# A two-layer convolution and pooling trunk on eight cores: another order and another feed for its beginning

**Profile.** One profiled execution on the slowest core, in us unless ns is written; L12 is line 12 of the kernel. 1 busy time (PEld: TensorE's weight loads), 2 busy tenths in 40 slices (PEclk: granted clock), 3 DMA queues, 4 the chain that ended last, 5 costly groups with the idle time before them and its releaser, 6 DMA issues.

```text
span 536.6 us, 10145 instructions; the slowest of 8 cores (534.3 to 536.6 us)
## 1 busy us (share of the span) xinstructions
PE 493.6 (92%) x2760; PEld 271.1 (51%) x2760; DVE 344.3 (64%) x520; ACT 279.7 (52%) x517; POOL 191.7 (36%) x290
## 2 busy tenths in 40 slices
PE   2569999799999999999999999999999999999880
PEld 0225555455555555555555555555555555555440
DVE  0354665842796758666766877676567758674467
ACT  3362345454755754656375665637464754643550
POOL 3311231211641642244155127315411643252073
PEclk9988999999999999999999999999999999999995
DMA  7999991000000000006946404000200210020033
GB/s 215 183 170 222 186 262 52 1 1 1 2 1 2 1 1 2 1 2 101 169 85 120 79 2 76 4 2 37 83 2 0 81 50 1 8 90 34 0 129 128
DMA packets 11127, 34.68 MB, mean 65 GB/s; under 512 B 1216, under 2 KB 6720, under 8 KB 9664
## 3 DMA queue, kind: packets, MB, share of 16 engines
q0 software_dynamic: 3728, 17.04, 19.0%
q1 hardware_dynamic: 7344, 16.98, 9.4%
HBM read 42.67 MB, written 8.39 MB: 95 GB/s over the span
## 4 chain that ended last, share of the span: by engine, by line
PE 85%; DVE 5%; issue 4%; ACT 3%; DMA 1%; DVEq 0%; ACTq 0%; SPq 0%
PE bank L373 58%; PE bank L416 21%; PE bank L388 3%; PE bank L424 3%; DVE s L571 2%; PE bank L406 1%; DMA x_sb<-xT 1%; DVE xs L525 1%; DVE ob L607 1%; ACT c L487 1%; DVE pb L578 1%; DVE c L547 0%; ACT L451 0%; ACT sqp L444 0%; ACT pn L451 0%
## 5 line engine op out<-in xcount | busy, mean ns | idle before, releaser
L373 PE MATMUL bank<-xs,win 128*128 128x416 bf16 (+2 forms) x1920 | 358.3, 340 | 9.6 <-DVE xs L525 9.3
L373 PEld LDWEIGHTS bank<-xs,win 128*128 128x128 bf16 x1920 | 188.6, 98 | 160.8 <-issue 16.2
L416 PE MATMUL bank<-y,wout 128*128 128x416 bf16 (+2 forms) x640 | 124.7, 340 | 1.0 <-DVE y L599 1.0
L669 POOL TENSOR_TENSOR y<-c,sz 128x416 bf16<-128x416 f32 (+2 forms) x40 | 46.5, 1162 | 183.5 <-DVE c L554 158.0
L678 POOL TENSOR_TENSOR x_sb<-x_sb,ob 128x416 f32<-128x416 f32 (+2 forms) x76 | 93.0, 1239 | 48.7 <-DVE ob L607 48.4
L482 ACT ACTIVATE sz<-bank 128x416 f32<-128x416 f32 (+2 forms) x80 | 41.1, 514 | 131.2 <-PE bank L373 130.2
L547 DVE SCALAR_TENSOR_TENSOR c<-ch,par_sb,c 128x416 f32<-128x416 f32 (+2 forms) x80 | 52.2, 652 | 70.0 <-ACT c L487 65.8
L416 PEld LDWEIGHTS bank<-y,wout 128*128 128x128 bf16 x640 | 62.9, 99 | 50.1 <-issue 3.2
L525 DVE SCALAR_TENSOR_TENSOR xs<-x_sb,par_sb,pn 128x416 bf16<-128x416 f32 (+1 forms) x80 | 62.9, 825 | 18.1 <-ACT pn L454 18.1
L495 ACT ACTIVATE ob<-bank 128x416 f32<-128x416 f32 (+2 forms) x80 | 40.7, 509 | 50.9 <-PE bank L416 50.2
L607 DVE SCALAR_TENSOR_TENSOR ob<-ob,par_sb,bl 128x416 f32<-128x416 f32 (+2 forms) x80 | 59.5, 778 | 11.1 <-ACT bl L509 11.1
(11 more groups left out here) (33 smaller groups left out, 244.2 us busy)
## 6 DMA issues: line engine op xcount, KB each, us to landing
x_sb<-xT SPq DMA_DIRECT2D x10, 832.0 KB, 14.8
win<-w_in POOLq DMA_DIRECT2D x7, 1024.0 KB, 13.9
oT<-x_sb SPq DMA_DIRECT2D x32, 208.0 KB, 2.0
wout<-w_out POOLq DMA_DIRECT2D x4, 1024.0 KB, 31.0
win<-w_in POOLq DMA_DIRECT2D x7, 512.0 KB, 17.5
win<-w_in POOLq DMA_DIRECT2D x6, 256.0 KB, 12.6
oT<-x_sb SPq DMA_DIRECT2D x8, 192.0 KB, 1.9
wpool<-w_pool POOLq DMA_DIRECT2D x1, 256.0 KB, 15.9
```

The lines of the kernel that those rows point to most:

```text
L373: mm = e.matmul(b[:, f:W], lhsT=win_sb[j][:, q, k, :], rhs=xs_of(l, i)[:, k, f:], start=(k == 0), stop=(k == KC - 1))
L416: mm = e.matmul(bank[:, fo:W], lhsT=wout_sb[:, b, k, :], rhs=y_of(l, i)[:, k, fo:], start=(k == 0), stop=(k == KC - 1))
L669: e.tensor_tensor(out=y_of(l, i)[:, b, fo:], in0=c_sb[n % 2][:, fo:], in1=sz_sb[z % 3][:, fo:], op=ALU.mult).then_inc(ya_done, 1)
```

**Starting point.**

- time, median of 3 runs: 537.82 us (537.41 to 538.4)
- profiled execution: 538.22 us; span of the slowest core 536.6 us (cores 534.3 to 536.6)
- TensorE (PE) busy: 493.6 us, 92% of the span, 2760 matmuls
- VectorE (DVE) busy: 344.3 us, 64%
- ScalarE (ACT) busy: 279.7 us, 52%
- GpSimd (POOL) busy: 191.7 us, 36%
- mean granted TensorE clock: 0.976 to 0.984
- chain that ended last: PE 85%, DVE 5%, issue 4%, ACT 3%, DMA 1%
- matmul waits in the chain's biggest line (L373): 9.6 us idle before it, 9.3 us of that put down to DVE xs

**Reference program.**

```python
D_MODEL, BATCH, SEQ, DEPTH = 1024, 2, 8192, 2      # all float32
A = P = 512; POOL_WINDOWS = (2, 4, 8, 16)          # four pool groups of 128 channels

def rmsnorm(x, g):
    return x * lax.rsqrt(jnp.mean(x * x, axis=-1, keepdims=True) + 1e-6) * g

for l in range(DEPTH):
    hn = rmsnorm(x, pre_norm[l])
    proj = hn @ w_in[l]                            # 1024 -> 3072
    b_a, c_a, h_a, z_a, u_b, z_b = split(proj)     # six times 512
    y_a = b_a * causal_depthwise_conv3(c_a * h_a, conv_w[l], conv_b[l])
    y_a = y_a * jax.nn.silu(z_a)
    # trailing mean over 2, 4, 8 or 16 tokens minus identity, 128x128 map per group, scale
    y_b = multiscale_pool(u_b, w_pool[l], pool_scale[l]) * jax.nn.silu(z_b)
    x = x + rmsnorm(concat(y_a, y_b) @ w_out[l], post_norm[l])
```

**Patch.** The first four blocks run in the order (j, i) = (0,0), (1,0), (0,1), (1,1), and tile 1 is normalised inside block (1,0). x of tiles 0 and 1 comes in quarters instead of halves; x of tile 1 is issued only once the third sixth of weight block 0 has landed, and the parameters ride between the two tiles. Weight block 1 comes in six parts, like block 0, and the weights wait for the first quarter of x. The odd squares of tiles 0 and 1 go to VectorE. Extra matmuls of 128 columns on the ones matrix, whose results nobody reads, are issued at the start and behind the four PO stages of tile 0. ScalarE runs one tiny Square before x is there. In the first block the matmuls of AC and AH alternate over k. Where no output projection came before, BP stands behind AZ instead of AH.

```diff
@@ -57,12 +57,16 @@
 
 
         close = finishing.pop(0) if finishing else {}
+        follows_out = bool(unsummed)
         put(("AC", l, j, i), *pre.get(0, ()))
-        put(("AH", l, j, i), *pooled)
-        pooled.clear()
+        put(("AH", l, j, i))
+        if follows_out:
+            put(*pooled)
+            pooled.clear()
         put_sums(0)
         put(*close.get(1, ()), *pre.get(1, ()))
-        put(("AZ", l, j, i), ("UH", l, j, i), *close.get(2, ()), *pre.get(2, ()))
+        put(("AZ", l, j, i), *pooled, ("UH", l, j, i), *close.get(2, ()), *pre.get(2, ()))
+        pooled.clear()
         put(*oms[:early])
         unsummed.extend(oms[:early])
         put_sums(2)
@@ -109,16 +113,20 @@
     put(("PF", 0, 0, 0), *[("XS", 0, k, 0) for k in range(KC)])
     put(("LW", 0, 0, 0), ("LW", 0, 1, 0), ("LW", 0, 2, 0), ("LW", 0, 3, 0), ("LO", 0, 0, 0), ("LO", 0, 1, 0))
     second = {
-        1: [("PQ", 0, 0, 1), ("PQ", 0, 1, 1)],
-        2: [("PO", 0, 0, 1), ("PO", 0, 1, 1), ("PQ", 0, 2, 1), ("PQ", 0, 3, 1)],
-        3: [("PO", 0, 2, 1), ("PO", 0, 3, 1), ("PF", 0, 0, 1)],
-        4: [("XS", 0, k, 1) for k in range(KC)],
+        2: [("PQ", 0, 0, 1), ("PQ", 0, 1, 1)],
+        3: [("PO", 0, 0, 1), ("PO", 0, 1, 1), ("PQ", 0, 2, 1), ("PQ", 0, 3, 1)],
+        4: [("PO", 0, 2, 1), ("PO", 0, 3, 1), ("PF", 0, 0, 1)] + [("XS", 0, k, 1) for k in range(KC)],
     }
     third = norm_of(0, 2)
     out = out_of(0, 0)
-    for j in range(NJ):
-        block(0, j, 0, [], second if j == 0 else third[2 * j - 4] if j > 1 else {})
-        block(0, j, 1, out[0:2] if j == NJ - 1 else [], third[2 * j - 3] if j > 1 else {})
+    block(0, 0, 0, [], {})
+    block(0, 1, 0, [], second)
+    block(0, 0, 1, [], {})
+    block(0, 1, 1, [], {})
+    block(0, 2, 0, [], third[0])
+    block(0, 2, 1, [], third[1])
+    block(0, 3, 0, [], third[2])
+    block(0, 3, 1, out[0:2], third[3])
     tiles = [(l, i) for l in range(DEPTH) for i in range(NT)]
     for n in range(2, len(tiles)):
         l, i = tiles[n]
@@ -168,6 +176,10 @@
 
         return s[1] == DEPTH - 1 and s[3] == NT - 1 and s[2] % 2 == 1
 
+    def square_on_dve(l, k, i):
+
+        return l == 0 and i < 2 and k % 2 == 1
+
     nA = count("AC")
     nB = count("BU")
     nSilu = count("AZ", "BU")
@@ -178,6 +190,9 @@
     nSM = count("SM")
     nOR = count("OR")
     nOX = count("OX")
+    squares = [(l, k, i) for _, l, _, i in nPN for k in range(KC)]
+    nSqD = {q: n + 1 for n, q in enumerate(q for q in squares if square_on_dve(*q))}
+    nSqA = {q: n + 1 for n, q in enumerate(q for q in squares if not square_on_dve(*q))}
     silus = list(nSilu)
     pools = list(nB)
     nXP = {s: n + 1 for n, s in enumerate(s for s in nOX if not on_dve(s))}
@@ -214,6 +229,7 @@
         par_sb = sb("par_sb", [128, NPAR], F32)
         ones_sb = sb("ones", [128, 128], BF16)
         corr_sb = sb("corr", [128, 16], F32)
+        warm_sb = sb("warm", [128, 1], F32)
         c_sb = [sb(f"c{i}", [128, W], F32) for i in range(2)]
         ch_sb = [sb(f"ch{i}", [128, CH + W], F32) for i in range(2)]
         ccarry_sb = sb("ccarry", [128, NJ, CH], F32)
@@ -230,8 +246,8 @@
         banks = [es.enter_context(nc.psum_tensor(f"bank{i}", [128, 512], F32)) for i in range(8)]
         post_bank, pre_bank = banks[6], banks[7]
 
-        d_x = [[sem(f"d_x{i}{h}") for h in range(2)] for i in range(NT)]
-        d_w0 = [sem(f"d_w0{q}") for q in range(6)]
+        d_x = [[sem(f"d_x{i}{h}") for h in range(4 if i < 2 else 2)] for i in range(NT)]
+        d_w0 = [[sem(f"d_w0{j}{q}") for q in range(6)] for j in range(2)]
         d_wa = [sem(f"d_wa{j}") for j in range(NJ)]
         d_wb = [sem(f"d_wb{j}") for j in range(NJ)]
         d_wout = [sem(f"d_wout{h}") for h in range(2)]
@@ -249,6 +265,7 @@
         ob_copied = sem("ob_copied")
         sq_done = sem("sq_done")
         sqp_done = sem("sqp_done")
+        sqp_done_dve = sem("sqp_done_dve")
         pre_ln = sem("pre_ln")
         pre_rstd = sem("pre_rstd")
         post_ln = sem("post_ln")
@@ -324,15 +341,18 @@
         with nc.Block() as block:
             @block.sync
             def _(e):
-                e.dma_start(out=par_sb[:], in_=par[:, :]).then_inc(d_par, 16)
                 for i in range(NT):
+                    if i == 1:
+                        e.dma_start(out=par_sb[:], in_=par[:, :]).then_inc(d_par, 16)
+                        e.wait_ge(d_w0[0][Q_Z], 16)
                     if i == 2:
-                        e.wait_ge(d_wb[1], 16)
+                        e.wait_ge(d_w0[1][Q_ZB], 16)
                     if i == 3:
                         e.wait_ge(d_wb[3], 16)
-                    for h in range(2):
-                        e.dma_start(out=x_sb[:, i, 4 * h:4 * h + 4, :],
-                                    in_=xT[i, :, 4 * h:4 * h + 4, :]).then_inc(d_x[i][h], 16)
+                    r = KC // len(d_x[i])
+                    for h, landed in enumerate(d_x[i]):
+                        e.dma_start(out=x_sb[:, i, r * h:r * h + r, :],
+                                    in_=xT[i, :, r * h:r * h + r, :]).then_inc(landed, 16)
                 n = 0
                 for s in plan:
                     kind, l, m, i = s
@@ -355,12 +375,12 @@
                     return bank_of(s)
 
                 def weights(l, j, q):
-                    if l == 0 and j == 0:
-                        e.wait_ge(d_w0[q], 16)
+                    if l == 0 and j < 2:
+                        e.wait_ge(d_w0[j][q], 16)
                     elif q == Q_C:
-                        e.wait_ge(d_wa[j], 16 * (l + (j > 0)))
+                        e.wait_ge(d_wa[j], 16 * (l + (j > 1)))
                     elif q == Q_U:
-                        e.wait_ge(d_wb[j], 16 * (l + (j > 0)))
+                        e.wait_ge(d_wb[j], 16 * (l + (j > 1)))
 
                 def project(s, q):
                     l, j, i = s[1:]
@@ -374,7 +394,13 @@
                                       start=(k == 0), stop=(k == KC - 1))
                     mm.then_inc(group_done, 1)
 
+                def stay_warm(n):
+
+                    for _ in range(n):
+                        e.matmul(banks[5][:, 0:128], lhsT=ones_sb[:], rhs=ones_sb[:], start=True, stop=True)
+
                 e.wait_ge(ones_set, 1)
+                stay_warm(16)
                 for s in plan:
                     kind, l, b, i = s
                     fi, fo = first_in(l, i), first_out(l, i)
@@ -384,12 +410,27 @@
                             e.wait_ge(pre_ln, t - 1)
                         for k in (2 * b, 2 * b + 1):
                             n = KC * (t - 1) + k + 1
-                            e.wait_ge(sqp_done, n)
+                            if square_on_dve(l, k, i):
+                                e.wait_ge(sqp_done_dve, nSqD[(l, k, i)])
+                            else:
+                                e.wait_ge(sqp_done, nSqA[(l, k, i)])
                             e.matmul(pre_bank[:, fi:W], lhsT=ones_sb[:], rhs=sqp_sb[n % 4][:, fi:], start=(k == 0),
                                      stop=(k == KC - 1)).then_inc(sqp_summed, 1)
+                        if (l, i) == (0, 0):
+                            stay_warm(10 if b < 3 else 20)
+                    elif s == ("AC", 0, 0, 0):
+                        weights(0, 0, Q_C)
+                        weights(0, 0, Q_H)
+                        for k in range(KC):
+                            e.wait_ge(xs_done, k + 1)
+                            for g, q in ((s, Q_C), (("AH", 0, 0, 0), Q_H)):
+                                mm = e.matmul(bank_of(g)[:, 0:W], lhsT=win_sb[0][:, q, k, :], rhs=xs_of(0, 0)[:, k, :],
+                                              start=(k == 0), stop=(k == KC - 1))
+                                if k == KC - 1:
+                                    mm.then_inc(group_done, 1)
                     elif kind == "AC":
                         project(s, Q_C)
-                    elif kind == "AH":
+                    elif kind == "AH" and s != ("AH", 0, 0, 0):
                         project(s, Q_H)
                     elif kind == "AZ":
                         project(s, Q_Z)
@@ -426,7 +467,8 @@
 
             @block.scalar
             def _(e):
-                e.wait_ge(d_par, 16)
+                e.wait_ge(ones_set, 1)
+                e.activation(out=warm_sb[:], in_=ones_sb[:, 0:1], func=AF.Square)
                 for s in plan:
                     kind, l, b, i = s
                     fi, fo = first_in(l, i), first_out(l, i)
@@ -434,10 +476,12 @@
                     if kind == "PQ":
                         t = nPN[("PF", l, 0, i)]
                         if l == 0:
-                            e.wait_ge(d_x[i][b // 2], 16)
+                            e.wait_ge(d_x[i][b * len(d_x[i]) // 4], 16)
                         else:
                             e.wait_ge(x_added, nXP[("OX", 0, 2 * b + 1, i)])
                         for k in (2 * b, 2 * b + 1):
```

(32 more changed lines are left out.)

**Forecast.** TensorE was taken to bound the run, incoming DMA its first 36 us. An 11 us gain and perhaps 1.4 us at BP, against 1 to 3 us of costs, were summed as 537.8 - 10 = 527.8 us, range 524.5 to 532.5 us.

**Outcome.** The kernel now needs 1.2% more time.

The changed kernel takes 544.64 us (median of 4 runs, 543.8 to 545.37) against 538.11 us of the kernel before on the same chip: 6.5 us more, ratio 1.0122, 95% interval 1.0103 to 1.0141. I had forecast 527.8 us.

What follows compares the result with a forecast made beforehand.

Steps and rivals of the forecast that it cites:

- The first projection starts at 14.5 to 15 us: Start of the kernel: with x of tile 1 held back, the first weights should be there when XS begins, 14.5 to 15 us.
- Six of the eight first blocks are left at 38.5 us instead of 49.6 us: First eight blocks: with x of both tiles and two weight blocks landed near 36 us, this point comes 11 us earlier.
- Tile 1 is normalised by then: First blocks: tile 1 is normalised by the time weight block 1's last sixth lands, part of the 11 us gain.
- 1 to 3 us for starved groups and a slower clock: Counted against the gain: 1 to 3 us for starved groups, a slower clock after them and uneven sharing between queues.
- BP behind AZ takes 1.4 us off the wait for pb: BP's new place: eight matmuls, perhaps 1.4 us, come off the 2.8 us wait for pb.
- Uneven sharing between the queues: DMA queues at the beginning: a cost set against the gain, named together with the 1 to 3 us, without its own size.
- the strongest way to the other side: Slower case: tile 1 normalised near 50 us, third weight block slips, TensorE idles twice more at lower clock; 540 us, slower 0.03.

**Why the prediction was wrong.**

The measured outcome, 6.5 us slower (538.11 to 544.64 us), was lost at two places of the beginning and nowhere behind them. The larger loss, 3.8 us on the median core, comes from tile 1's norm: in the new order the sums of its squares wait for squares that stand in VectorE's list behind the work of block (1,0), which itself waits for weights, so its XS (the write of the normalised tile) begins at 46 to 49 us instead of 34 to 36 us. With these squares alone moved back to ScalarE, the end of AH in block (3,1) falls back from 100.9 to 96.7 us, beside 97.1 us before, and the whole kernel becomes some 4.3 us faster. The second loss, 3.3 us, is the stretch behind it, where BP behind AZ makes the output projection wait for y: 1.9 us of it come at full clock (16.2 us instead of 14.25 us, with BP moved alone), the rest is TensorE at the lower clock.

Each row of the table is one kernel: the range over its cores of the start of XS of tile 1, the median end of AH of block (3,1) and the range of the distance from there to the next BP (where BP stands behind AZ, the 1.41 us of AZ are taken out), and the time over the kernel before. A star marks four cores of another chip, where the last column is a difference of spans.

| kernel | XS of tile 1, us | AH of (3,1) ends, us | to the next BP, us | over before, us |
|---|---|---|---|---|
| before | 33.7 to 35.7 | 97.1 | 14.2 to 14.3 | 0 |
| changed | 46.2 to 49.1 | 100.9 | 17.5 to 17.7 | 6.5 |
| changed, tile 1's squares on ScalarE * | 44.0 to 44.6 | 96.7 | 17.2 to 17.7 | 2.7 |
| changed, old order, norm places and feed * | 35.6 to 37.3 | 97.5 | 17.6 to 17.7 | 3.1 |
| changed, BP back behind AH * | 44.6 to 46.3 | 98.9 | 15.7 to 15.9 | 3.2 |
| changed, tile 1's norm earlier * | 44.3 to 45.8 | 97.8 | 16.0 to 18.9 | 3.9 |
| changed, norm earlier and BP back | 43.9 to 45.0 | 98.0 | 15.6 to 15.9 | 2.7 |
| changed, all squares on ScalarE, BP back, no extra matmuls | 44.0 to 46.5 | 98.0 | 14.2 to 15.9 | 3.1 |
| changed, old order, norm places and feed, BP back | 36.0 to 37.1 | 97.9 | 14.2 to 15.9 | 1.7 |
| before, BP behind AZ | 34.1 to 35.7 | 96.4 | 16.2 to 17.9 | 1.7 |

The parts do not add up one by one. With BP at its old place the new order and its feed cost some 1.5 us (1.7 to 3.2 us); with BP behind AZ they cost some 3.4 us (3.1 us to 6.5 us). Moving the squares or restoring the order takes all or nearly all of the first loss away, and putting BP back takes half of it: it is at its full size where late weights in block (1,0), y written before the squares, and the squares on VectorE meet. That BP's write of y is the link between the two is read from VectorE's order (y at 39.15 us, the squares at 39.70 us) and from the wait for squares, which shrank from 2.24 us to at most 1.3 us with BP back.

- **The first projection starts at 14.5 to 15 us, because holding x of tile 1 back lets the first weights in.** Held, a little late: it started at 15.39 us instead of 20.30 us, and the first weights landed at 13.9 us instead of 20.1 us; the alternation also needs the second sixth, which landed at 15.2 us. The idle time before it was indeed a DMA's although the profile named VectorE.
- **Six of the eight first blocks are left at 38.5 us instead of 49.6 us, 11 us less.** This is the step that failed. Block (0,1) began at 49.84 us, so two blocks were done no earlier than before. The transfers were not far off: x of tile 1 had landed at 32.8 us and the last sixth of weight block 1 at 39.4 us, where I had 36. What I left out is that TensorE takes its work in the order of the list. Block (1,0) now needs each weight as it lands (a wait of 4.48 us at 28.31 us, another at 34.54 us), the sums of tile 1's squares stand between and behind its projections, and the square they wait for stood on VectorE behind the convolution (2.24 us). The last sums ran at 45.40 us and XS began at 49.05 us, 16 us after x was there. Before, XS of tile 1 began at 35.71 us. That it would be ready in time was put into the sum without a look at the lists; even with its squares on ScalarE it began at 44 us.
- **Tile 1 is normalised by then, so no stall remains.** Failed with it. The stall at the entry of tile 1 moved and did not vanish: TensorE idled 3.58 us, then 24 matmuls took from 49.84 to 58.7 us, 8.9 us where 24 take 4.38 us at full pace. The kernel before had paid this same toll before its two blocks were done, so equal progress at 49.8 us meant some 4 us behind afterwards. With tile 1's norm moved forward block (0,1) still began at 46.6 us on the slowest core compared, since x of tile 1 itself was late: the order asks for two weight blocks and two tiles at once, and the DMA engines were full in both kernels (shares 0.88 to 1.09).
- **Against it stand 1 to 3 us for starved groups and a slower clock.** Far too small. The stall became several waits, with spells of 1.2 GHz between them: on the slowest cores 20.6 us at the lower level in the first 120 us instead of 6.8 us (14 to 20 us beside 7 to 14 us over all cores). Twice the pace over 13.8 us is at most 6.9 us, less the parts in which TensorE waited anyway; it is a part of the loss above and not a loss beside it. The Trainium skill, "TensorE: Matmul & The Clock Gate", section "HAM oscillation — how this bites in real kernels", describes a kernel whose every DMA wait is followed by a stretch at the lower clock, so that the cost is paid again each time; this trace agrees, with 0.85, 0.81, 0.83, 0.66 and later 0.91 where the kernel before had 0.85 and 0.81 only. Not every wait was followed so here: with BP moved alone, a wait of 3.2 us left the clock at 1.00 on four of eight cores.
- **BP behind AZ takes 1.4 us off the wait for pb.** The wait did shrink, from 2.76 to 1.31 us, as foreseen. But BP's result, y, is written by VectorE in the same order, and the first output projection needs it: a wait of 3.04 us appeared 5 us later. So this term had the wrong sign: moved alone the new place cost 1.7 us, with the clock at 1.00 behind it on half of the cores. In the changed kernel the clock fell there on all cores, the eight matmuls behind the wait took 2.83 us instead of 1.52 us, and this place cost 3.3 us.
- **Uneven sharing between the queues.** Right in kind. The Trainium skill, "DMA: Bandwidth & Descriptors", section "Issuing engines are not separate DMA queues", says that transfers of all issuing engines run on the same 16 DMA engines and interleave; here x of tile 1, issued from 17.0 us on beside the queued weights, took until 32.8 us for 1.7 MB, while the first sixth of weight block 1 took 18.7 us from issue to landing.

Of the strongest way to the other side, late normalisation of tile 1 near 50 us and waits at the lower clock, the first half is what happened (49.05 us); its second half, a late third weight block, did not: TensorE was busy without a gap from 60 to 100 us.

In the old order, with the feed, the norm's places and BP as before, the shared squares hurt less: a sum waited 1.28 us for one, and XS of tile 1 began about 1 us later than before. The extra matmuls are out of it: without them the ratio was 1.0115, with them 1.0122. Not settled is why the lower clock followed a wait of about 3 us on some cores and not on others with the same kernel. And the rows with a star come from another chip than the changed kernel, on which the kernel before had spans less than 1 us apart, so differences against it hold to about 1 us.

**What to carry to other kernels.**

Before counting a gain from earlier data, follow the data to the stage that uses it in every in-order engine's list: here x of tile 1 lay ready for 16 us. A small job moved onto another engine takes its place in that engine's list, and what stands ahead of it there may wait for something late. An order that works on one tile with two weight blocks needs twice the weights per microsecond of TensorE, so each weight block that lands late (here until 39.4 us) holds up everything listed behind it. Test the parts of a change together as well as alone: here three repairs, each made alone, gave back some 4 us of a loss of 6.5 us. And do not compare blocks done at one moment if one kernel has paid its stall and the other has it still ahead.

**What the runs showed of the hardware that was unexpected.**

- The lower clock is granted in spells after waits. The slowest core had 20.6 us of it in the first 120 us instead of 6.8 us; over the cores of one execution it was 14 to 20 us in the changed kernel and 7 to 14 us in the kernel before.
- The same wait is not always followed by it, even in one execution of one kernel: behind 3.2 us for y, with BP moved alone, the clock in the stretch from 100 to 120 us was 1.00 on four cores and 0.91 on the other four, and the stretch with that wait took 16.2 us on the first and 17.9 us on the others. In the changed kernel it was 0.91 on all eight.
- The clock column can say 1.00 where matmuls run at half pace: the first projections of the kernel before came 0.35 us apart on core 3, where later ones came 0.18 us apart, with 1.00 in the column. On core 0 it says 0.60 for such a stretch.
- 66 matmuls to keep TensorE busy ahead of the first projection changed nothing beyond the noise in the end: ratio to the kernel before 1.0122 with them, 1.0115 without.
